# A decoder layer on eight cores: the recurrent projection as plain float32 pairs, and one ring of 13 buffers

### Which function is being tuned?

```python
def _rg_lru(xr, w_a, b_a, w_x, b_x, lam):
    xb = xr.reshape(bsz, seq, RNN_BLOCKS, RNN_BLOCK)
    r = jax.nn.sigmoid(jnp.einsum('bshi,hij->bshj', xb, w_a).reshape(bsz, seq, D_RNN) + b_a)
    i = jax.nn.sigmoid(jnp.einsum('bshi,hij->bshj', xb, w_x).reshape(bsz, seq, D_RNN) + b_x)
    ...
    _, h = lax.associative_scan(combine, (a, u), axis=1)

def _hybrid_mixer(x, w_in, ...):
    proj = x @ w_in + b_in
    xr, gr, ca, cg, g_rnn, g_conf = jnp.split(proj, IN_SPLITS, axis=-1)
    xr = _causal_dwconv(xr, rnn_conv_w, rnn_conv_b)
    h = _rg_lru(xr, rnn_w_a, rnn_b_a, rnn_w_x, rnn_b_x, rnn_lambda)
    y_rnn = (h * jax.nn.gelu(gr)) @ w_rnn_out
    c = _causal_dwconv(ca * jax.nn.sigmoid(cg), conf_dw_w, conf_dw_b)
    c = jax.nn.silu(_layer_norm(c, conf_ln_g, conf_ln_b))
    y_conf = c @ w_conf_out + b_conf_out
    merged = jax.nn.sigmoid(g_rnn) * y_rnn + jax.nn.sigmoid(g_conf) * y_conf
    return merged @ w_mix_out

def reference(x, mem, ...):
    mix = _hybrid_mixer(x, ...)
    x = _layer_norm(DN_ALPHA * x + mix, ...)
    x = _layer_norm(DN_ALPHA * x + _memory_cross_attention(x, mem, ...), ...)
    return _layer_norm(DN_ALPHA * x + _peer(x, ...), ...)   # 128 expert rows of u and of v a token
```

### Which lines change?

All 13 ring buffers exist from the start, and x has a place of its own in place of passing through the ring. The projection and the gates read the loaded float32 data directly, with two matmuls of 64 output columns for each 128 x 128 block of weights; the splitting on ScalarE and VectorE and the copy of the window's x on GpSimd go. The gate weights have two buffers in place of one. Loads of `mem` and of the norm rows wait for other events.

```diff
-RING, MORE = 7, 6
-SLOTS_ALL = RING + MORE
+SLOTS_ALL = 13
...
-    order = [("xw", 0), ("xr", 0), ("xw", 1), ("xw", 2), ("xw", 3)]
+    order = [("xr", 0)]
...
-                def xr(c, s):
-
+                def xr(c):
+
+                    in_ring(pe, ("xr", c))
                     if c:
                         pe.wait_ge(V.sem, V.at(f"xp{c - 1}"))
-                    pe.wait_ge(w_lo_made, 2 * c + s + 1)
-                    for k in range(HK):
-                        kk = s * HK + k
+                    for k in range(KC):
                         if c == 0 and k % 4 == 0:
-                            pe.wait_ge(x_lo_made, kk // 4 + 1)
-                        wh, wl = w_hi[s][:, k * P:(k + 1) * P], w_lo[s][:, k * P:(k + 1) * P]
-                        xh, xl = x_hi[:, kk * SEQ:(kk + 1) * SEQ], x_lo[:, kk * SEQ:(kk + 1) * SEQ]
-                        pe.matmul(xr_bank, wh, xh, start=kk == 0, stop=False)
-                        pe.matmul(xr_bank, wh, xl, start=False, stop=False)
-                        ins = pe.matmul(xr_bank, wl, xh, start=False, stop=kk == KC - 1)
-                    ins.then_inc(xr_half, 1)
+                            pe.wait_ge(x_in_at[k // 4], 16)
+                        for j in range(2):
+                            ins = pe.matmul(xr_bank[j * OWN:(j + 1) * OWN, :],
+                                            tile(("xr", c))[:, k * P + j * OWN:k * P + (j + 1) * OWN],
+                                            x_in[:, k * SEQ:(k + 1) * SEQ], start=k == 0, stop=k == KC - 1)
+                    ins.then_inc(tile_used.sem, tile_used.mark(("xr", c)))
...
                     for j in range(2):
-                        wh, wl = gw_hi[:, j * P:(j + 1) * P], gw_lo[:, j * P:(j + 1) * P]
-                        pe.matmul(psum[:, 2 + j, :], wh, xc_hi[:, :], start=True, stop=False)
-                        pe.matmul(psum[:, 2 + j, :], wh, xc_lo[:, :], start=False, stop=False)
-                        ins = pe.matmul(psum[:, 2 + j, :], wl, xc_hi[:, :], start=False, stop=True)
+                        for h in range(2):
+                            w = gw[pair_of % 2][:, start + j * P + h * OWN:start + j * P + (h + 1) * OWN]
+                            ins = pe.matmul(psum[h * OWN:(h + 1) * OWN, 2 + j, :], w, xc[:, :], start=True, stop=True)
...
-                def w_his(c, s):
-                    in_ring(act, ("xr", c))
-                    if c:
-
-                        act.wait_ge(xr_half, 2 * c + s - 1)
-                    act.activation(w_hi[s][:, :], tile(("xr", c))[:, s * HALF:(s + 1) * HALF], ACT.Copy)\
-                       .then_inc(w_hi_made, 1)
-
...
-                def w_los(c, s):
-                    dve.wait_ge(w_hi_made, 2 * c + s + 1)
-                    dve.tensor_tensor(w_lo[s][:, :], tile(("xr", c))[:, s * HALF:(s + 1) * HALF],
-                                      w_hi[s][:, :].bitcast(F32), ALU.subtract).then_inc(w_lo_made, 1)
```

More of the change, by code:

```diff
@@ L76 @@
 GATES = GATE_PAIR * 2 * P
-ROOM = 3200
+ROOM = 3392
 EARLY_DOTS = 8
@@ L125 @@
 LATER += [(n, k) for n in ("v", "xo", "pq") for k in range(HK if n == "pq" else KC)]
-MORE_FROM = LATER[0]
 def load_order():
-    order = [("xw", 0), ("xr", 0), ("xw", 1), ("xw", 2), ("xw", 3)]
+    order = [("xr", 0)]
     for c, tiles in enumerate(SLOTS):
@@ L170, in program @@
         soft = sb("softmax", [P, 8])
-        ring = [sb(f"ring{i}", [P, D]) for i in range(RING)]
+        ring = [sb(f"ring{i}", [P, D]) for i in range(SLOTS_ALL)]
         tm = [sb(f"work{i}", [P, HALF]) for i in range(3)]
@@ L177, in program @@
         actx = ExitStack()
+        x_in = sb("x_in", [P, KC * SEQ], ctx=actx)
         xc = sb("lru_conv", [P, SEQ], ctx=actx)
-        r1 = {i: sb(f"conv{i}", [P, HALF], ctx=actx) for i in range(2)}
         xp = sb("lru_padded", [P, RNN_K - 1 + SEQ], ctx=actx)
         la, ix, av, tv, sq = (sb(f"lru_{n}", [P, SEQ], ctx=actx) for n in ("la", "ix", "a", "tanh", "root"))
-        gw = sb("lru_gates", [P, GATES], ctx=actx)
-        gw_hi, gw_lo = (sb(f"lru_gates_{n}", [P, 2 * P], F32R, actx) for n in ("hi", "lo"))
-        xc_hi, xc_lo = (sb(f"lru_conv_{n}", [P, SEQ], F32R, actx) for n in ("hi", "lo"))
+        gw = [sb(f"lru_gates{i}", [P, GATES], ctx=actx) for i in range(2)]
         mask = sb("mask", [P, SEQ], ctx=actx)
+        r1 = {i: sb(f"conv{i}", [P, HALF], ctx=actx) for i in range(2)}
         cst = sb("softplus", [P, 8 * KC], ctx=actx)
         cstat = sb("conf_stats", [P, 4 * OWN], ctx=actx)
[L188 to L192, removed]
         actx.close()
@@ L204, in program @@
         mem = sb("mem", [P, 2 * D], ctx=bctx)
-        ring += [sb(f"ring{RING + i}", [P, D], ctx=bctx) for i in range(MORE)]
         bctx.close()
@@ L267, in program @@
             sem(n) for n in ("vec_in", "const_in", "mask_in", "norm_rows_in", "out_sent"))
[L268 to L272, removed]
+        gw_in = [sem(f"gates_in{i}") for i in range(2)]
+        x_in_at = [sem(f"x_in{q}") for q in range(4)]
         row_in = {n: sem(f"in_{n}") for n in ("b_cg0", "b_cg1", "b_ca0", "b_ca1") + ROWS[2:]}
@@ L280, in program @@
         before = {}
-        turn = list(range(RING))
+        turn = list(range(SLOTS_ALL))
         for t in order_a + order_b:
-            if t == MORE_FROM:
-                turn = list(range(RING, SLOTS_ALL)) + turn
             i = turn.pop(0)
@@ L300, in xown, with xwin @@
         def xown(k):
-            return x96[:, (k + 1) * WIN - OWN:(k + 1) * WIN]
+            return x_in[:, (k + 1) * SEQ - OWN:(k + 1) * SEQ]
+        def xwin(k):
+            return x_in[:, (k + 1) * SEQ - WIN:(k + 1) * SEQ]
         def load_row(eng, name, dst):
@@ L325, in load @@
                     old = before[t]
[L327 to L335, removed]
+                    if old is not None:
                         sp.wait_ge(tile_used.sem, tile_used.at(old))
@@ L338, in load, with load_x @@
                     sp.dma_start(tile(t)[:, 0:n], dram[t[0]][t[1]]).then_inc(loaded[place[t]], 16)
+                def load_x(q):
+                    sp.dma_start(x_in[:, q * D:(q + 1) * D], dram["xw"][q]).then_inc(x_in_at[q], 16)
+                load_x(0)
                 for t in order_a:
                     load(t)
-                    if t == ("xw", 3):
+                    if t == ("xr", 0):
+                        for q in range(1, 4):
+                            load_x(q)
                         sp.dma_start(vec[:, :], dram["vecs"]).then_inc(vec_in, 16)
                         sp.dma_start(mask[:, :], dram["mask"].to_broadcast([P, SEQ])).then_inc(mask_in, 16)
-                        sp.dma_start(gw[:, :], dram["gates_w"][0]).then_inc(gw_in, 16)
+                        sp.dma_start(gw[0][:, :], dram["gates_w"][0]).then_inc(gw_in[0], 16)
                     if t == ("xr", 1):
@@ L348, in _ @@
                     if t == ("rnn", KC - 1):
-                        sp.wait_ge(xr_half, 2 * KC)
+                        sp.wait_ge(V.sem, V.at("conf_out"))
                         sp.dma_start(mem[:, :].rearrange("p (m n) -> p m n", m=2),
                                      dram["mem"].rearrange("(m p) n -> p m n", p=P)).then_inc(mem_in, 16)
+                for t in order_b:
+                    load(t)
+                    if t == ("mix", KC - 2):
+                        sp.wait_ge(V.sem, V.at("merged"))
                         sp.dma_start(ln_rows[:, :], dram["ln_rows"]).then_inc(ln_in, 16)
                         sp.dma_start(row_pick[:, :], dram["ln_row_pick"]).then_inc(ln_in, 16)
-                for t in order_b:
-                    load(t)
                     if t == ("pq", 0):
@@ L376, in _ @@
                 pool.memset(xp[:, 0:RNN_K - 1], 0.0).then_inc(G.sem, G.mark("pad"))
[L378 to L382, removed]
                 pool.wait_ge(V.sem, V.at("o_tm"))
@@ L428, in window_tile @@
                             for g in range(OWN // HALO):
-                                to, own = b * OWN + g * HALO, x96[:, k * WIN + (1 + g) * HALO:k * WIN + (2 + g) * HALO]
+                                to, own = b * OWN + g * HALO, xwin(k)[:, (1 + g) * HALO:(2 + g) * HALO]
                                 pe.matmul(win_own[t[0][:2]][to:to + HALO, :], own,
@@ L434, in window_tile @@
                             ins = pe.matmul(win_halo[t[0][:2]][b * HALO:(b + 1) * HALO, :],
-                                            x96[:, k * WIN:k * WIN + HALO],
+                                            xwin(k)[:, 0:HALO],
                                             tile(t)[:, r * HALF + b * M:r * HALF + (b + 1) * M],
@@ L465, in lru_gates @@
                 def lru_gates(c):
-                    pe.wait_ge(V.sem, V.at(f"gw_lo{c}"))
-                    pe.wait_ge(V.sem, V.at(f"xc_lo{c}"))
+                    pair_of = c // GATE_PAIR
+                    pe.wait_ge(gw_in[pair_of % 2], 16 * (pair_of // 2 + 1))
+                    pe.wait_ge(V.sem, V.at(f"conv{c}_3"))
                     if c:
```

(43 more changed lines are left out.)

### What did one profiled run look like?

One profiled execution on the slowest core, in us unless ns is written; L12 is line 12 of the kernel. 1 busy time (PEld: TensorE's weight loads), 2 busy tenths in 40 slices (PEclk: granted clock), 3 DMA queues, 4 the chain that ended last, 5 costly groups with the idle time before them and its releaser, 6 DMA issues.

```text
span 1163.6 us, 11506 instructions; the slowest of 8 cores (1156.1 to 1163.6 us)
## 1 busy us (share of the span) xinstructions
PE 946.5 (81%) x4712; PEld 448.6 (39%) x4712; DVE 518.0 (45%) x899; ACT 212.4 (18%) x285; POOL 129.3 (11%) x148
## 2 busy tenths in 40 slices
PE   4799999999889999898679996825999768666665
PEld 3455455555445556333126531712434322111111
DVE  4334478778774743401001000489999870000001
ACT  4334133433234553300001100110000000000000
POOL 1000000000000000000000010042334322322310
PEclk9999999999999999898999999766555658999999
DMA  9998799999999989999999999899999999999996
GB/s 261 314 320 276 240 327 330 335 331 333 339 323 348 311 291 311 321 349 345 335 347 340 335 342 339 271 324 345 344 320 347 344 326 343 345 331 340 346 327 239
DMA packets 54852, 376.26 MB, mean 323 GB/s; under 512 B 6392, under 2 KB 7032, under 8 KB 10000
## 3 DMA queue, kind: packets, MB, share of 16 engines
q1 hardware_dynamic: 33328, 235.80, 60.4%
q0 software_dynamic: 18432, 134.23, 33.9%
q10 hardware_dynamic: 3040, 5.51, 1.8%
HBM read 373.94 MB, written 0.52 MB: 322 GB/s over the span
## 4 chain that ended last, share of the span: by engine, by line
DMA 40%; PE 37%; DVE 12%; issue 7%; ACT 3%; ACTq 1%; SPq 0%; POOL 0%; DVEq 0%; POOLq 0%
DMA ring<-d_peer_v,expert_rows 16%; PE psum L417 8%; DMA ring<-d_peer_u,expert_rows 6%; PE psum L460 4%; PE psum L461 4%; PE psum L462 4%; PE psum L430 4%; DMA ring<-d_cg 3%; DMA ring<-d_k 3%; DMA ring<-d_xo 3%; DMA ring<-d_q 3%; DMA ring<-d_mix 2%; PE psum L646 2%; DVE work L1407 2%; DMA ring<-d_rnn 2%
## 5 line engine op out<-in xcount | busy, mean ns | idle before, releaser
L767 PE MATMUL psum<-ring,act_spread 128*64 128x512 f32 x512 | 124.7, 612 | 64.5 <-DMA ring<-d_peer_v,expert_rows 64.5
L750 PE MATMUL psum<-x_rows,pick_row 128*128 128x512 f32 x256 | 140.9, 681 | 22.6 <-DVE work L1407 22.2
L1407 DVE SCALAR_TENSOR_TENSOR work<-ring,psum 128x1024 f32<-128x1024 f32 x128 | 148.0, 1218 | 13.1 <-DMA ring<-d_peer_u,expert_rows 11.5
L460 PE MATMUL psum<-x_hi,w_hi 128*128 128x512 f32 x256 | 103.1, 403 | 16.0 <-DVE w_lo L1008 14.1
L417 PE MATMUL psum<-ring,work 128*64 128x512 f32 x384 | 92.8, 622 | 25.4 <-DMA ring<-d_xo 10.7
L1246 DVE SCALAR_TENSOR_TENSOR residual<-residual,psum 128x1024 f32<-128x1024 f32 x3 | 3.7, 1221 | 244.8 <-PE psum L767 194.3
L461 PE MATMUL psum<-x_lo,w_hi 128*128 128x512 f32 x256 | 101.1, 395 | 0.0
L462 PE MATMUL psum<-x_hi,w_lo 128*128 128x512 f32 x256 | 101.0, 395 | 0.0
L750 PEld LDWEIGHTS psum<-x_rows,pick_row 128*128 128x128 f32 x256 | 62.4, 301 | 100.0 <-DVE work L1407 98.4
L417 PE MATMUL psum<-ring,x_window 128*64 128x512 f32 x384 | 87.5, 598 | 10.1 <-DMA ring<-d_gconf 6.3
L767 PEld LDWEIGHTS psum<-ring,act_spread 128*64 128x64 f32 x512 | 32.2, 138 | 157.5 <-DMA ring<-d_peer_v,expert_rows 109.0
(11 more groups left out here) (226 smaller groups left out, 1047.3 us busy)
## 6 DMA issues: line engine op xcount, KB each, us to landing
ring<-d_xr SPq DMA_DIRECT2D x16, 1024.0 KB, 14.6
ring<-d_cg SPq DMA_DIRECT2D x16, 1024.0 KB, 17.9
ring<-d_ca SPq DMA_DIRECT2D x16, 1024.0 KB, 13.9
ring<-d_gr SPq DMA_DIRECT2D x16, 1024.0 KB, 10.8
ring<-d_grnn SPq DMA_DIRECT2D x16, 1024.0 KB, 12.0
ring<-d_gconf SPq DMA_DIRECT2D x16, 1024.0 KB, 17.4
ring<-d_rnn SPq DMA_DIRECT2D x16, 1024.0 KB, 16.1
ring<-d_cfo SPq DMA_DIRECT2D x16, 1024.0 KB, 10.3
```

Source lines behind the costliest of these rows:

```text
L460: pe.matmul(xr_bank, wh, xh, start=kk == 0, stop=False)
L750: ins = pe.matmul(psum[:, 2 + 2 * (i % 3) + b, :], pick[:, t * QUAD:(t + PARTS) * QUAD], x_rows[:, k * HALF + b * BANK:k * HALF + (b + 1) ...
L767: ins = pe.matmul(psum[k * OWN:(k + 1) * OWN, b, :], spread[:, n * OWN:(n + 1) * OWN], ring[g % SLOTS_ALL][:, k * HALF + b * BANK:k * HALF ...
L1407: dve.scalar_tensor_tensor(junk[k][:, :], ring[t % SLOTS_ALL][:, k * HALF:(k + 1) * HALF], 1.0, pair(1 + i % 3), ALU.mult, ALU.mult, accum ...
```

### How long did it take before?

| what | value |
|---|---|
| time, median of 3 (lowest to highest) | 1186.7 us (1182.35 to 1187.36) |
| span of the profiled execution, slowest core | 1163.6 us |
| read from HBM | 373.94 MB, 322 GB/s over the span |
| TensorE busy | 946.5 us (81%) |
| VectorE, ScalarE busy | 518.0 us, 212.4 us |
| chain that ended last, by engine | DMA 40%, PE 37%, DVE 12%, issue 7% |

### What happened to the run time?

New time over old: 1.0213, so slower.

The change made the kernel slower: 1212.5 and 1206.0 us against 1182.4 to 1187.4 us, a ratio of 1.0213 with a 95% interval of 1.0153 to 1.0273. So about 25 to 28 us were added, where 22 us fewer were forecast. In some executions part of the cores shows a lower granted clock and the time is longer (before once took 1240.3 us, after 1235.2 and 1298.7 us); the ratios leave such executions out, and where the text picks cores, it leaves such cores out.

The account below looks back on a forecast made before the run. TensorE and DMA were taken to limit the mixer in turns, DMA the rest; lost DMA time of 17.4 and 5.5 us, 23 us together, 22 us kept, gave 1164 us, 8 times in 10 between 1153 and 1176.

Parts of the forecast that it names:

- The projection: Mixer: from 19.1 us a chunk for the extra products to 7.3 us a chunk; about 190 us of TensorE work goes.
- the two extra ones: Mixer: the two extra products the change removes, put at 768 matmuls of about 0.40 us, 305 us in all.
- The window tiles: Mixer, first 180 us: 3.4 us each against about 3.1 us to load; TensorE still lags by some 25 us.
- 13 buffers: Mixer, first 180 us: they about cover the some 25 us by which TensorE lags behind the loads.
- the prize: Mixer: the gain is the lost DMA time, 17.4 us in four stretches and 5.5 us in others, 23 us together.
- The later stages: After the mixer: bound by DMA, with the same bytes, they move forward as a whole, keeping 22 us.
- The splitting on VectorE and ScalarE: Mixer: the splitting was mostly beside the path; no size given.
- The way to a slower kernel that was named: Mixer: less busy TensorE gets the lower clock, matmuls of twice the length limit again, about 1215 us; slower 0.05.

### Why was the prediction wrong?

The prediction was on the wrong side: 1164 us forecast, faster, and 1206 to 1213 us measured beside 1182 to 1187 us for the kernel before. The main cause of the slowdown is that the new matmuls take TensorE longer, in a stage that it bounds: 13.9 us for the projection of a chunk where the three split products took 11.2 us. In the mixer TensorE was busy 486.4 us in place of 443.6 us, and the mixer ended 42.8 us later, by the means of eight cores in the two traces. With TensorE's part changed alone, and the old ring and all splitting kept, the mixer ended at 515.4 us, against 479.3 us before and 519.7 to 522.1 us with the whole change, and the cores at the full clock took 1193.1 us in the mean, where the cores of before took 1159.8 to 1162.5 us on that chip.

Step by step:

- The projection was to fall from 19.1 to 7.3 us a chunk: this step failed, on both sides. The 19.1 us added up the busy times of three lines whose matmuls alternate and overlap; one starts every 0.227 us, and the chunk took 11.2 us. The 768 matmuls in that sum were all three products, and not the two extra ones that it named. The 7.3 us took each record for a matmul; a plain float32 matmul leaves two (1024 records for 512 matmuls), and the chunk took 13.9 us. About 190 us less became about 43 us more. With every second step left out the chunk did take 7.0 us, the DMA share at 87 to 145 us was 1.00, and the lowest time was 1151.0 us, beside 1166.5 us for the kernel before on that chip. That is 15 us less where 22 us were forecast, so with that term as forecast the sum comes out near, by one execution.
- The window tiles were to take 3.4 us each, nearly as slow as the 3.1 us of their load: the same error of adding lines that alternate. They took 2.6 us each. TensorE lagged behind the loads all the same (DMA share 0.84 and 0.78 at 87 to 145 us), as its busy time was full there.
- 13 buffers were to cover about all of the lag of TensorE: this failed too. TensorE idled 38.8 us in the mixer, as before the change (38.9 us). The next chunk's projection tile was loaded early and freed late, and the load queue, which issues in order, stood up to 31.8 us at its buffer with free ones behind it. With that tile loaded where it is used, one line changed, the kernel took 1172.0 us in place of 1197.7 us on the same chip, and idle time in the mixer fell from 35.4 to 18.5 us. That takes back 25.7 of the 28.3 us that the change had cost there. The stop alone is not the loss: with every second step left out the queue still stood up to 26.4 us, with the DMA share at 1.00 from 58 to 450 us. Beside the longer projection it did cost time, as the one-line change shows.
- The mixer loses DMA time while TensorE is busy, and that time was the prize: the reading was right, the way to it was not. At 87 to 145 us the DMA share fell further, to 0.63 and 0.73.
- The later stages were to move as a whole with the end of the mixer: about right between the two traces, where the mixer ended 42.8 us later and the cores 38.7 us later. It did not hold with the loads in order of use (below).
- The splitting on VectorE and ScalarE was taken to be mostly beside the path: right as far as the runs show. Both lost over 50 us of work; with three products of the old cost, no splitting and 13 buffers, the four cores at the full clock were only 6 to 13 us faster than the cores of before, for all of it together.
- The way to a slower kernel that was named, a lower granted clock in the mixer, was not what happened: it was 0.98 to 1.00 of full speed over the mixer on every core, before and after. That its time, 1215 us, is near the measured one is luck. Where TensorE did get less to do, with every second step left out, the clock over the mixer was 0.86 to 0.98; cores of kernels with more TensorE work fell as low as 0.88 too, so the runs do not show that less work is the reason.

So two things stand side by side. The added TensorE work causes the loss, in the old ring as in the new; the early load of the projection tile is what kept the larger ring from paying for that work. Either undone brings the mixer or the time back near that of before: with three products of the old cost in the new ring, the mixer ended at 478.2 us on the four cores at the full clock, and with the loads in order of use the ratio to before is 1.0018. Not run is the kernel with both, three products and the loads in order of use. With the loads in order of use the mixer still ended 17 us later than in the trace of before, while the timed difference on one chip is 2.6 us. The traces say where the rest went: the later stages took 666.8 us in place of 680.1 us. By the end of the mixer the kernel with the loads in order had moved 158.7 MB, and the one before 152.3 MB; at 0.33 MB a us, an estimate from the rates of the later stages, the 6.4 MB are worth 19 us to stages that wait for DMA. The estimate has the right sign and is too large, and the whole change had moved only 156.0 MB in its trace on that chip with later stages of 667.9 us, so the size of this effect stays open.

### What carries over to other kernels?

Before a matmul is priced from a row, count the matmuls in the code and compare with the row's count, and take the cost of an alternating group from its first start to its last end, not from the sum of its lines. Before buffers are added to a ring that is filled in order, ask which tile holds its place longest beyond its turn: a tile loaded ahead of its use can stop every load behind it, here for up to 31.8 us, whatever the number of buffers. A cheaper form of a product is cheaper only on the engine that bounds the stage; taking over 50 us off each of two other engines did not pay for 43 us more on TensorE.

### What did the runs show of the hardware?

- Two plain float32 matmuls of 64 output columns, side by side, cost TensorE 0.87 us for 512 columns of data, and three float32r products of 128 columns 0.68 us. Sparing the splitting therefore costs more of TensorE than it spares.
- The same kernel differed from one set of runs to the next by more than effects of one per cent: the lowest times of the kernel before in three sets were 1182.4, 1166.5 and 1168.0 us. Sizes of a few per cent are therefore taken within one set.
- In one execution of the kernel with three products and the new ring, a core with a clock of 0.88 over the mixer had TensorE busy for 490.8 us there, where a core at 0.99 had 442.8 us for the same instructions, and took 44 us longer in all.
